# The opening of a two-layer step re-ordered: smaller first stages, weights in halves, chunks in turn every two K steps

## What was changed

The first two stages take one K slice each (two loads of 1 MB, eight K blocks of 256 columns), the other seven two slices as before. The three chunks take turns every two steps, in the order 2, 0, 1 and 1, 0, 2 by turns. Weights of the opening come in halves of a quarter (0.5 MB), a slot each. The entries before the first step are placed anew: normalisation's sums and the first quarter of its scaling ahead of the first modulation sum, the rest behind it, and column sums ahead of the split of the weights. ScalarE loads the table for the square root after its first square. The order of loads in the queue is written out.

```diff
-STAGES = 8
-HALVES = [half for q in range(4) for half in (
-    [(1, 0), (0, 0), (1, 1), (0, 1), (2, 0), (2, 1)] if q == 0 else
-    [(0, 2 * q), (1, 2 * q), (1, 2 * q + 1), (0, 2 * q + 1), (2, 2 * q), (2, 2 * q + 1)])]
+ROUNDS = KT // 2
+STAGES = [[0], [1]] + [[2 * r, 2 * r + 1] for r in range(1, ROUNDS)]
+ENTRIES = [2 * len(ks) for ks in STAGES]
+def round_order(r):
+    return (2, 0, 1) if r % 2 == 0 else (1, 0, 2)
+OPENING = [(2, 0), (0, 0), (2, 1), (0, 1), (1, 0), (1, 1)]
+OPENING += [(c, 2 * r + i) for r in range(1, ROUNDS) for c in round_order(r) for i in range(2)]
+HALVES = [(c, r) for r in range(ROUNDS) for c in round_order(r)]
+UNITS = [[(c, h)] for c, h in HALVES if c < FIRST]
+UNITS += [[(c, h), (c, h + 1)] for c, h in HALVES if c >= FIRST and h % 2 == 0]
...
     pre(0, "square")
-    for i in range(4):
-        pre(0, "first_ada", 0, i)
-        if i == 1:
-            pre(0, "norm")
-    pre(0, "first_weights")
+    pre(0, "norm")
+    pre(0, "first_ada", 0, 0)
+    pre(0, "norm_rest")
+    pre(0, "first_ada", 0, 1)
     pre(0, "first_cols", 0)
-    for k in range(2):
-        pre(0, "h", 0, k)
-    for i, n in enumerate((0, 1, 2, 2)):
-        first(n, "first_ada", 1, i)
-    first(3, "first_cols", 1)
-    for k in range(2, 4):
-        first(3, "h", 0, k)
-    for b in range(2, STAGES):
-        at_ = 12 * (b // 2 - 1) + 4
-        ada, cols, h = ((0, 1, 2, 4), 5, 6) if b % 2 == 0 else ((5, 6, 7, 8), 9, 10)
-        for i in range(4):
-            first(at_ + ada[i], "first_ada", b, i)
-        first(at_ + cols, "first_cols", b)
-        for k in range(2 * b, 2 * b + 2):
-            first(at_ + h, "h", 0, k)
+    pre(0, "first_weights", 0)
+    pre(0, "h", 0, 0)
+    pre(0, "first_weights", 1)
+    first(0, "first_ada", 1, 0)
+    first(1, "first_ada", 1, 1)
+    first(1, "first_cols", 1)
+    first(1, "h", 0, 1)
+    for n, i in ((2, 0), (3, 1), (4, 2), (4, 3)):
+        first(n, "first_ada", 2, i)
+    first(4, "first_cols", 2)
+    for k in STAGES[2]:
+        first(5, "h", 0, k)
+    for b in range(3, len(STAGES)):
+        at_ = 6 * (b - 2)
+        for i, n in enumerate((0, 1, 2, 2)):
+            first(at_ + n, "first_ada", b, i)
+        first(at_ + 3, "first_cols", b)
+        for k in STAGES[b]:
+            first(at_ + 4, "h", 0, k)
...
+    def opening_loads():
+        yield from (("first_ada", 0, 0), ("first_ada", 0, 1), ("mm", 0), ("mm", 1))
+        yield from (("first_ada", 1, 0), ("first_ada", 1, 1), ("mm", 2))
+        yield from (("first_ada", 2, i) for i in range(4))
+        yield from (("mm", 3), ("mm", 4))
+        for b in range(3, len(STAGES)):
+            for i in range(4):
+                yield ("first_ada", b, i)
+                if i < 3:
+                    yield ("mm", 3 * (b - 2) + 2 + i)
+        yield ("mm", 3 * ROUNDS - 1)
...
-                    for j in range(4):
-                        last = pe.matmul(out[32 * j:32 * j + 32, :], cond[:, 4 * i + j, :],
-                                         raw_first[:, slot, CW * j:CW * (j + 1)], start=True, stop=True)
+                    n_, ks = 2 * P * len(STAGES[b]), KT // ENTRIES[b]
+                    for s in range(ks):
+                        j = s % 4
+                        last = pe.matmul(out[32 * j:32 * j + 32, 0:n_], cond[:, ks * i + s, :],
+                                         raw_first[:, slot, n_ * s:n_ * (s + 1)], start=s < 4, stop=s >= ks - 4)
...
                     act.activation(mixed[:, t, :], x[:, t, :], ACT.Square, accum_out=stat[:, 4, t:t + 1])\
                         .then_inc(x_squared, 1)
+                    if layer == 0 and t == 0:
+                        act.wait_ge(x_squared, 1)
+                        act.activation(junk[:, 0:1], stat[:, 4, 0:1], ACT.Sqrt)
```

More of the change, by code:

```diff
@@ L77 @@
 FIRST = 3
-STAGES = 8
 KEPT, SPILLED = 0, (1, 2)
-HALVES = [half for q in range(4) for half in (
-    [(1, 0), (0, 0), (1, 1), (0, 1), (2, 0), (2, 1)] if q == 0 else
-    [(0, 2 * q), (1, 2 * q), (1, 2 * q + 1), (0, 2 * q + 1), (2, 2 * q), (2, 2 * q + 1)])]
+ROUNDS = KT // 2
+STAGES = [[0], [1]] + [[2 * r, 2 * r + 1] for r in range(1, ROUNDS)]
+STAGE_OF = {k: b for b, ks in enumerate(STAGES) for k in ks}
+ENTRIES = [2 * len(ks) for ks in STAGES]
[4 more added lines that the diff above has]
+HALVES = [(c, r) for r in range(ROUNDS) for c in round_order(r)]
 HALVES += [(c, h) for c in range(FIRST, len(CHUNKS)) for h in range(KT // 2)]
 NTH_HALF = {ch: n for n, ch in enumerate(HALVES)}
[L85 to L89, removed]
+UNITS = [[(c, h)] for c, h in HALVES if c < FIRST]
+UNITS += [[(c, h), (c, h + 1)] for c, h in HALVES if c >= FIRST and h % 2 == 0]
+NTH_UNIT = {ch: n for n, unit in enumerate(UNITS) for ch in unit}
+STAYS = []
+for c_, k_ in OPENING:
+    if c_ in SPILLED:
+        if STAYS and STAYS[-1][0] == c_:
+            STAYS[-1][2] = k_
+        else:
+            STAYS.append([c_, k_, k_])
+NTH_STAY = {(c, k): n for n, (c, a, b) in enumerate(STAYS) for k in range(a, b + 1)}
 def bank_set(c):
@@ L111, in pre @@
         at.setdefault(("pre", c), []).append(entry)
-    steps = [(c, 2 * h + i) for c, h in HALVES[:FIRST * KT // 2] for i in range(2)]
     def first(n, *entry):
-        put(*steps[n], *entry)
+        put(*OPENING[n], *entry)
     pre(0, "square")
-    for i in range(4):
-        pre(0, "first_ada", 0, i)
-        if i == 1:
-            pre(0, "norm")
-    pre(0, "first_weights")
-    pre(0, "first_cols", 0)
-    for k in range(2):
-        pre(0, "h", 0, k)
-    for i, n in enumerate((0, 1, 2, 2)):
-        first(n, "first_ada", 1, i)
-    first(3, "first_cols", 1)
-    for k in range(2, 4):
-        first(3, "h", 0, k)
-    for b in range(2, STAGES):
-        at_ = 12 * (b // 2 - 1) + 4
-        ada, cols, h = ((0, 1, 2, 4), 5, 6) if b % 2 == 0 else ((5, 6, 7, 8), 9, 10)
-        for i in range(4):
-            first(at_ + ada[i], "first_ada", b, i)
-        first(at_ + cols, "first_cols", b)
-        for k in range(2 * b, 2 * b + 2):
-            first(at_ + h, "h", 0, k)
[L142 to L145, removed]
+    pre(0, "norm")
+    pre(0, "first_ada", 0, 0)
+    pre(0, "norm_rest")
+    pre(0, "first_ada", 0, 1)
+    pre(0, "first_cols", 0)
+    pre(0, "first_weights", 0)
[17 more added lines that the diff above has]
+            first(at_ + 4, "h", 0, k)
+    for c, _, k in STAYS:
+        for t in range(TOKS):
+            put(c, k, "spill", c, k, t)
     pre(L1, "cols", SHIFT_BLOCK)
@@ L173, in timetable @@
             for t in range(TOKS):
-                put(FIRST - 1, 12 + t, "evac", c, t)
+                put(FIRST - 1, 14 + t // 2, "evac", c, t)
             continue
         if c == SPILLED[0]:
[L178 to L181, removed]
+            first(-4, "evac", c, 1)
+            first(-3, "turn", c, 0)
+            first(-2, "evac", c, 2)
+            first(-2, "turn", c, 1)
+            put(FIRST, 0, "turn", c, 2)
             continue
@@ L234, in places @@
     yield ("pre", 0)
[L235 to L238, removed]
+    for c, s in OPENING:
+        yield ("at", c, s)
+    for c in range(FIRST, len(CHUNKS)):
+        yield ("pre", c)
+        for s in range(KT):
             yield ("at", c, s)
@@ L250, in hybrid_step @@
     assert len(nth_side) == len(side)
-    loads, fetched = [], 2
+    def opening_loads():
[9 more added lines that the diff above has]
+        yield ("mm", 3 * ROUNDS - 1)
+    loads = list(opening_loads())
+    fetched = 3 * ROUNDS
     for p in places():
@@ L257, in hybrid_step @@
             n = NTH_HALF[p[1], p[2] // 2] + (3 if p[1] < FIRST else 2)
[L258 to L262, removed]
+            if n < len(HALVES) and NTH_UNIT[HALVES[n]] == fetched:
+                loads.append(("mm", fetched))
+                fetched += 1
         for e in table.get(p, ()):
[L264 to L267, removed]
             if e[0] == "ada":
                 loads += [("ada", e[1], e[2] + i) for i in range(e[3])]
-    assert [x[1] for x in loads if x[0] == "mm"] == list(range(len(QUARTERS)))
+    assert [x[1] for x in loads if x[0] == "mm"] == list(range(len(UNITS)))
+    assert [x for x in loads if x[0] == "first_ada"] == [e for e in side if e[0] == "first_ada"]
     nth_first = {x: n for n, x in enumerate(x for x in loads if x[0] == "first_ada")}
@@ L458, in wait_chunk, with wait_spilled @@
             eng.wait_ge(mm_done, NTH_HALF[c, KT // 2 - 1] + 1)
-        def wait_spilled(eng, c, q, t):
-            eng.wait_ge(spilled, TOKS * (2 * q + c - 1) + t + 1)
+        def wait_spilled(eng, n, t):
+            eng.wait_ge(spilled, TOKS * n + t + 1)
         def wait_load(eng, *what):
@@ L474, in half_source @@
         def half_source(half):
-            c, h = HALVES[half]
-            n = nth_load["mm", NTH_QUARTER[c, h // 2]]
-            return raw[:, n % RAW, (h % 2) * 2 * CW:(h % 2 + 1) * 2 * CW]
+            u = NTH_UNIT[HALVES[half]]
+            n = nth_load["mm", u]
+            i = UNITS[u].index(HALVES[half])
```

(98 more changed lines are left out.)

## The program it belongs to

```python
mod = jax.nn.silu(cond) @ w_ada[l] + b_ada[l]           # 2048 x 6144
shift, scale, gate = jnp.split(mod[:, None, :], 3, axis=-1)
h = rmsnorm(x, norm_pre[l]) * (1 + scale) + shift
proj = h @ w_in[l]                                      # 2048 x 5120
...                                                     # attention and FFT, or pooling and gating
x = x + gate * rmsnorm(concat @ w_out[l], norm_post[l])
```

## Baseline

| | before |
|---|---|
| median of three runs | 1225.6 us (1225.44 to 1225.65) |
| profiled execution: its own time, span | 1227.19 us, 1225.4 us |
| TensorE busy | 1167.2 us (95%) |
| VectorE, ScalarE busy | 516.0 us (42%), 421.9 us (34%) |
| DMA moved over the span | 234.91 MB, mean 192 GB/s |
| mean DMA rate, 20 to 30 us | 369 GB/s |
| TensorE busy, 60 to 80 and 80 to 100 us | 19.27 and 20.00 us |

### Profiler output for the unedited kernel

One profiled execution on the slowest core, in us unless ns is written; L12 is line 12 of the kernel. 1 busy time (PEld: TensorE's weight loads), 2 busy tenths in 40 slices (PEclk: granted clock), 3 DMA queues, 4 the chain that ended last, 5 costly groups with the idle time before them and its releaser, 6 DMA issues.

```text
span 1225.4 us, 14045 instructions
## 1 busy us (share of the span) xinstructions
PE 1167.2 (95%) x5692; PEld 884.0 (72%) x5692; DVE 516.0 (42%) x798; ACT 421.9 (34%) x653; POOL 16.5 (1%) x33
## 2 busy tenths in 40 slices
PE   3899999999999999999999699999999999999994
PEld 0465677777777777777777377788888888878883
DVE  3345465445455442243332553325534433343333
ACT  3323243333355342233322572222333222233331
POOL 0000010000000000010000000000000000000000
PEclk9999999999999999999999799999999999999998
DMA  9999974447355465457755734643344344333413
GB/s 330 337 318 294 296 248 137 181 149 298 138 199 214 180 240 220 158 208 291 271 222 188 313 134 177 243 153 130 129 138 134 107 137 137 117 109 119 137 35 104
DMA packets 106993, 234.91 MB, mean 192 GB/s; under 512 B 4737, under 2 KB 37537, under 8 KB 98097
## 3 DMA queue, kind: packets, MB, share of 16 engines
q1 hardware_dynamic: 104304, 224.41, 51.9%
q0 software_dynamic: 2192, 7.49, 1.9%
q10 hardware_dynamic: 432, 2.11, 0.5%
HBM read 230.32 MB, written 3.67 MB: 191 GB/s over the span
## 4 chain that ended last, share of the span: by engine, by line
PE 92%; DVE 2%; ACT 2%; DMA 2%; issue 1%; SPq 0%; DVEq 0%; ACTq 0%
PE bank L676 26%; PE bank L678 25%; PE bank L677 25%; PE bank L637 4%; PE bank L698 2%; PE bank L784 1%; DVE x L1123 1%; DMA raw_first<-in_w_ada 1%; PE bank L767 1%; DMA raw<-in_w_in 1%; PE bank L734 1%; PE bank L829 1%; PE bank L728 1%; PE bank L774 1%; PE bank L795 1%
## 5 line engine op out<-in xcount | busy, mean ns | idle before, releaser
L676 PE MATMUL bank<-w_hi,h_op 128*128 128x512 f32 x1152 | 475.2, 413 | 4.2 <-DVE h_op L1227 4.2
L678 PE MATMUL bank<-w_hi,h_op 128*128 128x512 f32 x1152 | 452.6, 393 | 0.0
L677 PE MATMUL bank<-w_lo,h_op 128*128 128x512 f32 x1152 | 451.1, 392 | 0.0
L1076 DVE TENSOR_TENSOR w_lo<-raw,w_hi 128x1024 fp32r<-128x1024 f32 x224 | 272.5, 1222 | 268.5 <-ACT w_hi L866 268.0
L866 ACT ACTIVATE w_hi<-raw 128x1024 fp32r<-128x1024 f32 x224 | 234.5, 1054 | 243.6 <-PE bank L678 236.1
L676 PEld LDWEIGHTS bank<-w_hi,h_op 128*128 128x128 f32 x1152 | 217.7, 189 | 92.9 <-issue 51.3
L678 PEld LDWEIGHTS bank<-w_hi,h_op 128*128 128x128 f32 x1152 | 217.3, 189 | 48.9
L677 PEld LDWEIGHTS bank<-w_lo,h_op 128*128 128x128 f32 x1152 | 218.1, 189 | 40.6 <-issue 1.0
L676 PE MATMUL bank<-w_hi,o_low 128*128 128x512 f32 x192 | 76.4, 398 | 0.0
L678 PE MATMUL bank<-w_hi,o_low 128*128 128x512 f32 x192 | 74.9, 390 | 0.0
L677 PE MATMUL bank<-w_lo,o_low 128*128 128x512 f32 x192 | 74.9, 390 | 0.0
(11 more groups left out here) (166 smaller groups left out, 711.7 us busy)
## 6 DMA issues: line engine op xcount, KB each, us to landing
raw<-in_w_in SPq DMA_DIRECT2D x80, 1024.0 KB, 5.2
raw<-in_w_ada SPq DMA_DIRECT2D x64, 1024.0 KB, 7.3
raw_first<-in_w_ada SPq DMA_DIRECT2D x64, 512.0 KB, 5.9
raw<-in_w_out SPq DMA_DIRECT2D x32, 1024.0 KB, 5.1
x<-in_x_sample SPq DMA_DIRECT2D x2, 1024.0 KB, 9.5
out_y_sample<-x SPq DMA_DIRECT2D x8, 256.0 KB, 3.1
x<-in_x_prompt SPq DMA_DIRECT2D x1, 1024.0 KB, 5.0
bias_rows<-in_ada_rows POOLq DMA_DIRECT2D x4, 256.0 KB, 2.9
```

The costliest lines, as they stand in the source:

```text
L676: pe.matmul(out, operand(layer, kind, 0, k, t), hi, start=k % group == 0, stop=False)
L677: pe.matmul(out, operand(layer, kind, 0, k, t), lo, start=False, stop=False)
L678: last = pe.matmul(out, operand(layer, kind, 1, k, t), hi, start=False, stop=k % group == group - 1)
L1076: dve.tensor_tensor(w_lo[:, half % WRING, :, :].rearrange("p k n -> p (k n)"), src, hi, ALU.subtract)\
```

## A guess before measuring

TensorE was taken to bound the kernel, except in its opening, which waits for data. Terms of -11.3, -2.5 and +6.6 us summed to -7.2 us, giving 1218.4 us, between 1213.5 and 1223.

## Measured

New time over old: 1.004, so close to no change.

| | before | after |
|---|---|---|
| median | 1225.65 us (1225.44 to 1225.91, 5 runs) | 1229.89 us (1229.34 to 1233.94, 5 runs) |
| ratio to before | | 1.004, 95% interval 1.0024 to 1.0055 |
| profiled execution, its span | 1227.19 us, 1225.4 us | 1229.59 us, 1227.8 us |
| first step of the projection starts | 35.45 us | 26.50 us |
| step 6 (the first one of the second round) starts | 62.13 us | 63.52 us |

The change made the kernel 4.2 us slower; the two profiled executions lie 2.4 us apart, and that part can be followed in them. Most of the other 1.8 us is in the execution that was profiled before: at 1227.19 us it is slower than all five in the table, and its step 4, behind the wait for h of the second stage, ran at a granted TensorE clock of 0.50 (1.2 GHz, 54 to 56 us).

A forecast was written before the change was run, and what follows sets the result against it.

The forecast's parts named there:

- The first product 11.3 us earlier, near 24.1 us: Opening: halved first stage and smaller first weights let the input projection start near 24.1 instead of 35.45 us, removing 11.3 us.
- A modulation product no longer waits for a side bank in the steady part, 2.5 us: Steady part: two steps between h and the next modulation product remove its side-bank wait, about 2.5 us less.
- Two modulation products move into the busy part, 2 us: Opening: only two, not four, modulation loads are multiplied in idle time; two more at 1.0 us each add 2 us.
- The wait for the second stage 0.6 us longer: After two steps: the wait previously at 51.10 to 54.02 us returns, some 0.6 us longer as sums and transposes follow at once.
- A new wait of 2 us ahead of step 6, and 1 us of slow matmuls behind it: Before step 6: stage 2's h, transposed after step 5, adds about 2 us of waiting and perhaps 1 us of slow matmuls.
- The fourth load of a stage: up to 1 us in all: Each stage's fourth load has two steps to land, adding up to 1 us in all.
- The forecast's own way to a slower kernel: Loads: 512-byte pieces at half rate, three-slot ring stalling every stage 2 us; start at 30, 1230 us; slower given 0.05.

## Afterwards

### Why the prediction was wrong

The forecast was 1218.4 us, a gain of 7.2 us; measured were 1229.89 us, a loss of 4.2 us. **The main cause is a load order that the sum did not follow:** the weights for the fourth pair of steps (6 and 7, counted from 0) were issued behind the fourth modulation load of the third stage, which waits for a ring slot. They were issued at 44.2 us, and VectorE, in order, kept a modulation sum behind the split of these weights, so that TensorE stood still for 3.82 us and then ran at 1.2 GHz (a granted clock of 0.50) from 54 to 60 and from 64 to 66 us. With nothing changed but these two weight loads issued ahead of the waiting one the kernel took 1220.25 us, 9.6 us less.

Point by point:

- *The first product 11.3 us earlier, near 24.1 us.* Right in kind, sized 2.4 us too large: it started at 26.50, 8.95 us earlier. The second modulation load, 1 MB behind one that should be there at 16.00, was due at 18.9 by the 2.9 us per MB that the larger pieces of before showed; it was there at 20.37, as 512-byte pieces moved at 287 to 295 GB/s and 1 KB pieces at 338 to 358 GB/s. Its product took 1.93 us, where the later ones take 1.0 us, and sum, transposes and h stand behind it.
- *A modulation product no longer waits for a side bank in the steady part, 2.5 us.* Right: TensorE stood idle there for 2.2 us in three waits before, at most 0.7 us each (the 1.0 us that the forecast read is time in the chain of waits), and in none after.
- *Two modulation products move into the busy part, 2 us.* They take 1.0 us each there. From step 6 to the first exponential the changed kernel with the two loads ahead takes 135.11 us and the kernel before 135.75 us: 2 us more and 2.2 us less should cancel, and nearly do.
- *The wait for the second stage 0.6 us longer.* Right: 2.92 us before, and 3.40 us after without the transposes of the sums in it (3.83 us from 34.50 to 38.33, less 0.43 us).
- *A new wait of 2 us ahead of step 6, and 1 us of slow matmuls behind it.* Right: 1.97 us, and 1.6 us in step 6 (3.81 us, against 2.23 us at the higher clock). It is not what the forecast missed. With the two loads ahead and the third stage's products and h placed a step earlier, the wait went and the kernel took 1220.11 us, the same as with the loads alone, because a wait of 2.17 us for the fourth modulation load came in its place.
- *The fourth load of a stage: up to 1 us in all.* **This is the step that failed.** The ring was looked at for what the load itself would cost where it is used, and it cost nothing there. What stands behind it in the queue was not looked at, nor what stands behind that in VectorE's order. The forecast's own way to a slower kernel, loads at half the rate and a stall of 2 us at every stage, was not it either: the smaller pieces kept five sixths of the rate, there is one stall, at the third stage, and the list of TensorE's waits from 80 to 240 us shows a single one, of 0.6 us, on the attention.

With the two loads ahead the median is 1.9 us above the forecast, about what the start fell short (2.4 us). That is as it should be if the other terms hold; it does not prove each of them.

How the 3.82 us became 9.4 us can be read from the product behind step 6, which starts at 67.33 in the changed kernel and at 57.91 with the loads ahead. 3.82 us are the wait. About 4.4 us more arise between the fourth product and there (53.56 to 67.33, 13.8 us, against 9.4 us for the same work with the loads ahead, where the fourth product is the second half of a line of 1.92 us from 47.57 on), mostly at a granted clock of 0.50 where the other has 1.00. Some 1.5 us arise earlier, from 39.8 to 43 us, also at 0.50, and 0.4 us go off again, since the changed kernel had begun step 2 that much sooner (38.33 against 38.77). The 1.5 us can't be put down to the wait, which comes later. The Trainium skill, in "TensorE: Matmul & The Clock Gate", Part 1, names 1.2 GHz as the level of an idle engine and activity as what releases the higher one; the trace agrees behind the wait of 3.82 us, where the clock is 0.50 from 54 to 60 us.

What brought 5.5 us of the 9.6 us back without moving a load was the split of the late weights placed behind the sums: 1224.44 us. The weights landed as late as ever. So both queues were needed for the wait of 3.82 us: the one that issues loads and the one of VectorE.

What stays open: why the clock fell at 39.8 us in the changed kernel and in the one with the later split, and not in the one with the loads ahead. TensorE has the same instructions in all three up to there and the same wait of 2.5 us before; there is one profile of each. The mean granted clock of a whole execution says that the lower clock goes with the kernel and not only with the one profile: 0.980 to 0.983 in the five executions of the changed kernel, 0.985 to 0.989 in the nine with the loads ahead, 0.987 to 0.989 in 18 of the kernel before. It moves within a kernel too: of the nine, the six up to 1220.7 us have 0.989, the three of 1222.0 to 1224.3 us 0.985 to 0.987. How many of the 4.2 us are due to the clock isn't shown.

### What to carry to other kernels

When loads are put in one list by hand, ask of every load not only when it is needed but what waits behind it: a load that may have to wait for a slot goes behind all loads that need none. Then do the same for each engine that works in order: an operation that waits for a load stands ahead of others only if these can wait as long. A start that is 9 us earlier leaves less time between loads and their use, so an order that had slack before has to be gone through again, and idle DMA engines (0 GB/s at 42 to 44 us here) while another engine will soon wait for a load are the sign to look for.

### What the hardware showed besides

The smaller stages of the changed kernel read rows of 128 float32, 512 bytes, in place of 1 KB. The rate of the DMA engines from 16 to 28 us, in 40 slices, first before, then after:

```profile
GB/s 352 352 341 358 341 352 348 345 355 348 341 358 338 352 352 341 345 358 345 355 338 352 358 335 348 369 352 372 369 396 389 389 382 396 376 396 389 382 382 382
```

```profile
GB/s 288 287 294 292 287 292 292 304 314 319 352 374 377 362 416 362 408 326 358 333 305 302 297 294 290 288 290 295 287 292 292 288 290 288 288 295 290 287 292 294
```

With 512-byte pieces (the ends of the second line) it is 287 to 295 GB/s, with 1 KB pieces (the first half of the first) 338 to 358 GB/s: a fifth more time for the same bytes, at a DMA share over 1 in both. The Trainium skill, in "DMA: Bandwidth & Descriptors", Specifications, puts the smallest transfer for line rate at 512 bytes; the measurement differs and decides, 512 bytes were not enough here. The Trainium skill, in the same page's "Why small descriptors are slow", gives each packet a fixed overhead of about three cycles beside its beats of 32 bytes. An estimate by this page of the Trainium skill is 19/16 over 35/32, 9% more time, in the right direction and less than what was measured.

The wait for h ahead of step 6 was 1.96 or 1.97 us long in three kernels. Step 6 behind it took 2.23 us in the one with the two weight loads issued ahead (clock 1.00), and 3.81 us in the changed kernel (clock 0.50 from 64 to 66 us) and in the one with the later split (0.50 from 58 to 60 us). The length of the wait alone does not decide the clock that follows.
